# First mixer's weights cast into their slots, a seventh weight slot, and other loads and casts rescheduled

## The edit

Slots: a seventh weight slot (`fw6`, in memory that the first two jobs leave free after the first conditioning sums) serves jobs 0 and 1 in the order of `RING7`, and casts in job 0 run seven chunks ahead. Mixer weights: each of the eight is cast by GpSimd directly into the slot that the first mixer reads, SyncE writes it back to the scratch tensor, and only mixers 1 to 7 load it from there. The casts move from job 1 to the end of job 1 and jobs 2 and 3. Casts of the second feed-forward block's weights: four go to job 1. One conditioning vector (3) moves from job 0 to job 1 and the later ones are moved closer. Residuals of job 1: the last four of eight move from the "g" steps to the "o" steps of job 2. The clearing of `carry` moves to "o" step 11 of job 2.

```diff
+RING7 = (3, 4, 6, 0, 1, 5, 2)
...
-        (3, [(0, "o", 12), (0, "o", 14), (0, "o", 16), (0, "o", 18)], (0, "o", 20), (0, "o", 21)),
-        (5, [(1, "g", 4), (1, "g", 6), (1, "g", 8), (1, "g", 10)], (1, "g", 11), (1, "g", 12)),
...
+        (3, [(1, "g", 3), (1, "g", 5), (1, "g", 6), (1, "g", 8)], (1, "g", 9), (1, "g", 10)),
+        (5, [(1, "g", 10), (1, "g", 11), (1, "g", 12), (1, "g", 14)], (1, "g", 15), (1, "g", 16)),
...
-MIX_CASTS = {(1, 1): "F", (1, 5): "V", (1, 9): "G", (1, 13): "Q", (1, 17): "Y", (1, 20): "K", (1, 32): "O0", (3, 2): "O1"}
-CASTS = {2: (28, 31), 3: (8, 14, 24), 4: (2, 8, 14, 24), 5: (2, 8, 14, 24), 6: (2, 8, 14, 24)}
+MIX_CASTS = {(1, 36): "F", (1, 40): "V", (2, 6): "G", (2, 18): "K", (2, 29): "Q", (2, 32): "Y", (3, 2): "O0", (3, 18): "O1"}
+MIX_BACK = {(2, 8): "F", (2, 11): "V", (2, 17): "G", (2, 25): "K", (3, 1): "Q", (3, 5): "Y", (3, 9): "O0", (3, 25): "O1"}
+MIX_AFTER = dict(Q="F", Y="V", O0="G", O1="Q", F="Y", V="O0", G="O1", K="K")
+CASTS = {1: (3, 8, 13, 18), 3: (8, 14, 24), 4: (8, 14, 24), 5: (8, 14, 24), 6: (2, 8, 14, 24)}
...
-RES_AT = {1: (1, 7, 12, 18), 2: (1, 4, 6, 9, 11, 14, 16, 19)}
+RES_AT = {_j: (1, 7, 12, 18) for _j in range(2, NJ)}
+RES_AT.update({0: (1, 4, 6, 9, 11, 14, 16, 19), 1: (1, 6, 11, 16)})
+RES_OUT = {0: 4, 2: 5, 4: 6, 6: 7}
...
+        fw.append(at("fw6", [128, 2048], BF16, R + 32768))
...
-                    slot = ("fw", p % (6 if j < 2 else 5))
+                    slot = ("fw", RING7[p % 7] if j < 2 else p % 5)
...
-                if c < 6:
-                    k = (5, 6, 7, 7, 7, 7)[c]
+                if c < 7:
+                    k = (5, 6, 7, 7, 7, 7, 7)[c]
                     G_.wait_ge(d_stg[k].h, 16)
-                    if c == 5:
-                        G_.wait_ge(s_acc, 16)
+                    if c in (2, 5):
+                        G_.wait_ge(s_acc, {2: 8, 5: 16}[c])
                 else:
-                    free, value = released(0, c - 6)
+                    free, value = released(0, c - 7)
                     G_.wait_ge(free, value)
-                    G_.wait_ge(WB[c - 6][0], WB[c - 6][1])
+                    G_.wait_ge(WB[c - 7][0], WB[c - 7][1])
...
-                n = 8 * MGW[g]
-                G_.dma_start(out=wm_s[MG[g], :, 0:n], in_=wm_d[MG[g], :, 0:n]).then_inc(d_wm[g], 16)
+                t, land, _ = MW[0, g]
+                if g in "FVGK":
+                    G_.wait_ge(s_acc, 16 * 8 + 4 * ("FVGK".index(g) + 1))
+                else:
+                    used, value = dict(Q=(s_pf, 4), Y=(s_pv, 4), O0=(s_pg, 4), O1=(s_qk, 4))[g]
+                    G_.wait_ge(used, value)
+                    G_.wait_ge(MIX_KEPT[MIX_AFTER[g]][0], MIX_KEPT[MIX_AFTER[g]][1])
+                G_.dma_start(out=t[:].rearrange("p k c -> p (k c)"), in_=wm_d[MG[g], :, 0:8 * MGW[g]]).then_inc(land, 16)
...
+            def store_mw(name):
+
+                t, land, value = MW[0, name]
+                SP.wait_ge(land, value)
+                SP.dma_start(out=wm_s[MG[name], :, 0:8 * MGW[name]], in_=t[:].rearrange("p k c -> p (k c)")).then_inc(MIX_KEPT[name][0], 16)
```

More of the change, by code:

```diff
@@ L111 @@
     MOD_FIN[_fin] = _v
+MOD_LOAD = {(0, "g", 5): 4}
+for _ph, _j, _steps in (("g", 0, (10, 11, 12, 13)), ("o", 0, (23,)), ("g", 1, (0, 1, 3, 5, 7, 8, 10, 12, 13, 14, 16, 18, 19, 20)), ("o", 1, (0, 3, 5, 8, 11))):
+    for _s in _steps:
+        MOD_LOAD[_j, _ph, _s] = 1
 PE_AT = dict(qk=(0, 11), qkT=(3, 11), sc=(4, 11), pv=(6, 11), feat=(6, 11), k2T=(7, 11), st=(8, 11), rs=(9, 11), ro=(12, 11),
@@ L235, in build @@
         d_wf2 = [sem("cast_wf2_%d" % i) for i in range(4)]
[L236 to L239, removed]
+        d_back = [Land(sem("back_wm%d" % i)) for i in range(4)]
+        d_cast = [Land(sem("cast_wm%d" % i)) for i in range(4)]
+        MIX_SLOT = dict(F=0, V=1, G=2, K=3, Q=0, Y=1, O0=2, O1=0)
+        MIX_LAND = {g: d_cast[i].next() for g, i in MIX_SLOT.items()}
+        MIX_KEPT = {g: d_back[i].next() for g, i in MIX_SLOT.items()}
+        d_fw = [Land(sem("fw%d" % i)) for i in range(7)]
+        d_fp = [Land(sem("fp%d" % i)) for i in range(7)]
+        d_wb = [Land(sem("wb%d" % i)) for i in range(7)]
         d_stg = [Land(sem("stg%d" % i)) for i in range(8)]
@@ L383, in build @@
             d_stg[c].next()
-        WB = {c: d_wb[c % 6].next() for c in range(NCHUNK)}
+        WB = {c: d_wb[c % 7].next() for c in range(NCHUNK)}
         mod_land = {}
@@ L485, in build @@
                 s_ = (7 * m + k) % 3
-                MW[m, name] = (mw[s_],) + d_mw[s_].next()
-            MW[m, "K"] = (mk,) + d_mk.next()
+                MW[m, name] = (mw[s_],) + (d_mw[s_].next() if m else MIX_LAND[name])
+            MW[m, "K"] = (mk,) + (d_mk.next() if m else MIX_LAND["K"])
         CS = [d_cs.next() for m in range(NB)]
@@ L933, in before @@
                         T = T0 + t
+                        if T == 0:
+                            A.wait_ge(s_zero, 1)
                         A.wait_ge(s_qk, T + 1)
@@ L969, in before @@
                     if t is not None:
+                        if T0 + t == 0:
+                            A.wait_ge(s_zero, 2)
                         A.wait_ge(s_kT, T0 + t + 1)
@@ L977, in before @@
                         else:
-                            A.wait_ge(s_zero, 1)
+                            A.wait_ge(s_zero, 2)
                         A.activation(out=Sb[:, 0, :], in_=carry[:, t, :], func=AF.Copy).then_inc(s_sb, 1)
@@ L1032, in load_weights @@
             def load_weights(m, mn, h):
-                if m is not None and h in (3, 35):
+                if m and h in (3, 35):
                     name, used, value = {3: ("O0", s_pg, 4 * m + 4), 35: ("O1", s_qk, 4 * m + 4)}[h]
@@ L1039, in load_weights @@
                         load_mw(mn, name, used, value)
-                if mn is not None and h in (58, 64):
+                if mn and h in (58, 64):
                     name, used, value = {58: ("Q", s_pf, 4 * mn + 4), 64: ("Y", s_pv, 4 * mn + 4)}[h]
@@ L1045, in load_mw @@
                 t, land, _ = MW[m, name]
-                if m == 0:
-                    A.wait_ge(d_wm[name], 16)
+                if m == 1:
+                    A.wait_ge(MIX_KEPT[name][0], MIX_KEPT[name][1])
+                    if name in "FVGK":
+                        A.wait_ge(MIX_KEPT[MIX_AFTER[name]][0], MIX_KEPT[MIX_AFTER[name]][1])
                 A.wait_ge(used, value)
@@ L1241, in attn_norm @@
                     V.wait_ge(X2S[T - 4][0], X2S[T - 4][1])
+                if T == 0:
+                    V.wait_ge(OB[1, 1, 0][1], OB[1, 1, 0][2])
                 V.wait_ge(s_at, T + 1)
@@ L1282, in state @@
                 else:
-                    V.wait_ge(s_zero, 1)
+                    V.wait_ge(s_zero, 2)
+                    V.wait_ge(OB[1, 1, 1][1], OB[1, 1, 1][2])
                 for n in range(8):
@@ L1470, in residuals @@
             def residuals(j, f):
-                if j and f in RES_AT[NBK[j - 1]]:
-                    k = RES_AT[NBK[j - 1]].index(f)
+                if j and f in RES_AT[j - 1]:
+                    k = RES_AT[j - 1].index(f)
                     out_res(j - 1, k // 4, k % 4)
@@ L1581, in dve @@
                     mods(j, "o", s)
+                    if j == 2 and s in RES_OUT:
+                        out_res(1, 1, RES_OUT[s] - 4)
         def pool():
@@ L1641, in pool @@
                 x_root(0, tt)
-            for c in range(6):
+            for c in range(7):
                 cast(c)
@@ L1666, in pool @@
                     roots(j, 2 * f + 1)
-                    if j == 0 and f + 6 < NCHUNK:
-                        cast(f + 6)
+                    if j == 0 and f + 7 < NCHUNK:
+                        cast(f + 7)
                     if (j, f) in MIX_CASTS:
@@ L1676, in pool @@
                     G_.wait_ge(s_up, GI[2, NF - 1, 0])
-                    for s_ in (0, 1, 2, 3):
-                        G_.wait_ge(OB[1, 1, s_][1], OB[1, 1, s_][2])
                     for t in vbe:
                         G_.memset(t[:], 1.0)
-                    G_.memset(carry[:], 0.0)
                     G_.memset(PTs[:], 0.0).then_inc(s_zero, 1)
@@ L1694, in pool @@
                     if (j, NF + s) in MIX_CASTS:
-                        if i == 0:
+                        if j > 1:
                             G_.wait_ge(s_chunk, CI[j, nn, ci - 1])
                         else:
-                            G_.wait_ge(s_out, OI[j, nn, 0, 3])
+                            G_.wait_ge(s_out, OI[1, 0, 1, 3])
                         cast_mixer(MIX_CASTS[j, NF + s])
                     if NF + s in CASTS.get(j, ()):
-                        free, value = released(j, NF + s)
+                        free, value = (s_out, OI[1, 0, 1, 3]) if j == 1 else released(j, NF + s)
                         G_.wait_ge(free, value)
                         cast_second()
-                    if j == 0 and i == 1 and NF + 6 * nn + ci + 6 < NCHUNK:
-                        cast(NF + 6 * nn + ci + 6)
```

(35 more changed lines are left out.)

## The computation

```python
D_MODEL = 1024; BATCH = 8; SEQ = 4096; D_FF = 2816
...
def _swiglu(h, w_in, w_out):
    gate, up = jnp.split(h @ w_in, 2, axis=-1)
    return (jax.nn.silu(gate) * up) @ w_out
...
c_act = jax.nn.silu(c)
mod = (c_act @ w_cond[layer] + b_cond[layer])[:, None, :]  # (B,1,9D)
sh1, sc1, gt1, sh2, sc2, gt2, sh3, sc3, gt3 = jnp.split(mod, N_MOD, axis=-1)
# macaron half-step FFN 1
h = _rmsnorm(x, norm_pre[layer, 0]) * (1.0 + sc1) + sh1
y = _swiglu(h, ffn_w_in[layer, 0], ffn_w_out[layer, 0])
x = x + FFN_RES_WEIGHT * gt1 * _rmsnorm(y, norm_post[layer, 0])
# parallel head-group token mixing (attention window + gated recurrence)
h = _rmsnorm(x, norm_pre[layer, 1]) * (1.0 + sc2) + sh2
y = _token_mixer(h, w_mix_in[layer], w_mix_out[layer], attn_sinks[layer],
                 lower_bounds[layer], hgrn_gnorm[layer], cos, sin)
x = x + gt2 * _rmsnorm(y, norm_post[layer, 1])
# macaron half-step FFN 2
h = _rmsnorm(x, norm_pre[layer, 2]) * (1.0 + sc3) + sh3
y = _swiglu(h, ffn_w_in[layer, 1], ffn_w_out[layer, 1])
x = x + FFN_RES_WEIGHT * gt3 * _rmsnorm(y, norm_post[layer, 2])
```

## Where the time went without the edit

| what | before |
|---|---|
| time of the kernel, median of 3 runs | 2490.54 us (2488.97 to 2529.09) |
| time of the profiled execution | 2514.03 us |
| its span, on the slowest core (core 6) | 2513.0 us |
| spans of the eight cores | 2485.0, 2480.7, 2481.3, 2482.3, 2480.7, 2484.4, 2513.0, 2511.3 us |
| mean granted TensorE clock of the cores | 0.993, 0.994, 0.994, 0.999, 0.999, 0.995, 0.986, 0.986 |
| TensorE matmuls busy, core 6 | 2438.2 us (97%) |
| VectorE / ScalarE / GpSimd busy, core 6 | 55% / 37% / 8% |
| DMA moved, core 6 | 545.20 MB, mean 217 GB/s |

### Profiler output for the unedited kernel

One profiled execution on the slowest core, in us unless ns is written; L12 is line 12 of the kernel. 1 busy time (PEld: TensorE's weight loads), 2 busy tenths in 40 slices (PEclk: granted clock), 3 DMA queues, 4 the chain that ended last, 5 costly groups with the idle time before them and its releaser, 6 DMA issues.

```text
span 2513.0 us, 41549 instructions; the slowest of 8 cores (2480.7 to 2513.0 us)
## 1 busy us (share of the span) xinstructions
PE 2438.2 (97%) x13057; PEld 1169.3 (47%) x13314; DVE 1389.2 (55%) x2535; ACT 926.5 (37%) x1649; POOL 206.2 (8%) x292
## 2 busy tenths in 40 slices
PE   4999999999899999999999999999999999999998
PEld 2444444444444444444444444444444444444444
DVE  5752446545278377287386386386486475434243
ACT  2311221222444545445445445444444434222221
POOL 1001100000010110111101100100101001000000
PEclk9999889999999999999999999999999999999999
DMA  9999768869799889889889756666655755865653
GB/s 264 231 254 242 221 144 223 228 169 302 217 235 247 226 208 254 231 199 268 227 207 257 218 188 209 210 194 211 217 200 189 228 166 176 278 216 189 218 192 122
DMA packets 136306, 545.20 MB, mean 217 GB/s; under 512 B 16416, under 2 KB 18720, under 8 KB 123552
## 3 DMA queue, kind: packets, MB, share of 16 engines
q1 hardware_dynamic: 120688, 440.20, 54.7%
q0 software_dynamic: 6192, 43.00, 12.7%
q10 hardware_dynamic: 9216, 59.33, 7.7%
HBM read 516.78 MB, written 94.37 MB: 243 GB/s over the span
## 4 chain that ended last, share of the span: by engine, by line
PE 87%; DMA 7%; DVE 2%; issue 2%; ACT 0%; SPq 0%; DVEq 0%; POOL 0%; ACTq 0%; POOLq 0%
PE psum_all L598 22%; PE psum_all L558 21%; PE psum_all L574 21%; PE psum_all L627 4%; PE psum_all L724 4%; PE psum_all L620 4%; DMA wf_s<-fw 3%; PE psum_all L636 2%; DMA fw<-w_ffn 2%; PE psum_all L504 2%; DMA stg<-w_cond 1%; PE psum_all L638 1%; DVE Sf L1291 1%; DMA fw<-wf_s 1%; PE psum_all L612 1%
## 5 line engine op out<-in xcount | busy, mean ns | idle before, releaser
L598 PE MATMUL psum_all<-fw,act 128*128 128x512 bf16 x2252 | 539.8, 387 | 17.0 <-DMA fw<-w_ffn 5.0
L558 PE MATMUL psum_all<-hF,fw 128*128 128x512 bf16 x2240 | 543.8, 384 | 4.3 <-issue 1.3
L574 PE MATMUL psum_all<-hF,fw 128*128 128x512 bf16 x2234 | 543.7, 384 | 3.8 <-issue 1.3
L906 ACT ACTIVATE tg<-psum_all 128x512 f32<-128x512 f32 x352 | 209.9, 596 | 712.6 <-PE psum_all L558 695.3
L1174 DVE SCALAR_TENSOR_TENSOR tg<-tg,psum_all 128x512 f32<-128x512 f32 x352 | 240.7, 684 | 288.4 <-ACT tg L906 285.7
L598 PEld LDWEIGHTS psum_all<-fw,act 128*128 128x128 bf16 x2288 | 222.4, 99 | 284.4 <-issue 67.9
L558 PEld LDWEIGHTS psum_all<-hF,fw 128*128 128x128 bf16 x2288 | 220.5, 99 | 261.0 <-issue 34.9
L574 PEld LDWEIGHTS psum_all<-hF,fw 128*128 128x128 bf16 x2288 | 220.0, 99 | 260.3 <-issue 33.1
L1180 DVE SCALAR_TENSOR_TENSOR act<-tg,psum_all 128x512 bf16<-128x512 f32 x352 | 241.0, 685 | 81.2 <-PE psum_all L574 75.2
L1191 DVE TENSOR_TENSOR ob<-psum_all,G 128x512 f32<-128x512 f32 x112 | 74.8, 686 | 144.0 <-ACT tg L913 143.1
L913 ACT ACTIVATE tg<-psum_all 128x512 f32<-128x512 f32 x128 | 75.8, 599 | 197.0 <-PE psum_all L598 180.2
(11 more groups left out here) (162 smaller groups left out, 2389.2 us busy)
## 6 DMA issues: line engine op xcount, KB each, us to landing
fw<-wf_s SPq DMA_DIRECT2D x320, 512.0 KB, 6.9
mw<-wm_s ACTq DMA_DIRECT2D x53, 1024.0 KB, 9.7
fwe<-wf_s SPq DMA_DIRECT2D x96, 512.0 KB, 4.4
stg<-w_cond SPq DMA_DIRECT2D x36, 1024.0 KB, 15.7
xre<-x SPq DMA_DIRECT2D x40, 512.0 KB, 12.4
wf_s<-w_ffn POOLq DMA_DIRECT2D x17, 1024.0 KB, 15.3
fw<-w_ffn POOLq DMA_DIRECT2D x32, 512.0 KB, 13.9
wf_s<-fw SPq DMA_DIRECT2D x32, 512.0 KB, 20.4
```

The costliest lines, as they stand in the source:

```text
L558: mt = P.matmul(bank(b), lhsT=w3[:, kk, 0:128], rhs=h[:, kk, :], start=(kk == 0), stop=(kk == 7))
L574: mt = P.matmul(bank(b + 1), lhsT=w3[:, kk, 128:256], rhs=h[:, kk, :], start=(kk == 0), stop=(kk == 7))
L598: mt = P.matmul(bank(tt), lhsT=acts[i][:, f, tt * 128:(tt + 1) * 128], rhs=wt[:, (f - f0) * 512:(f - f0 + 1) * 512], start=(f == 0), stop= ...
L906: A.activation(out=tg[(gi - 1) % 2][:], in_=bank(2 * (p % 2)), func=AF.Tanh, scale=0.5).then_inc(s_tanh, 1)
```

## Timing with the edit

About level: a run takes 0.39% less time than it did.

The changed kernel took 2480.76 us (median of 7 runs) against 2489.76 us of the kernel before, which was timed beside it (median of 7 runs): a ratio of 0.9961, 95% interval 0.9951 to 0.9972, some 9 us faster. Some of these runs were disturbed by a lower clock on a whole die; the ratios leave them out, the medians are of all runs.

A forecast was written before the change was run, and what follows sets the result against it. TensorE was taken to bound the kernel, its matmuls busy for 97% of the span. The terms 5.0 + 2.2 - 1 = 6.2 us, taken from 2490.5 us, gave 2484.3 us; predicted 2484 us, range 2475 to 2493 us.

The forecast's parts named there:

- the slot cycle: Job 0's weight slots: write-back 20.4 us plus cast 13.3 us, 33.7 us, against 41.4 us for six chunks; slower transfers just fail.
- a seventh adds 6.9 us of slack: Job 0: one more weight slot gives 6.9 us of slack, so TensorE's 5.0 us wait for a cast chunk should go.
- the first term: Job 0: TensorE's wait for a cast chunk was expected to go, a gain of 5.0 us.
- Core 0 waited 4.5 us there and kept its clock: Job 0's wait for a cast chunk: core 0 at 1.00 after 4.5 us, so no gain from the clock was counted.
- the second term: Passage from job 1 to the first mixer: half of 4.5 us of waits for reloaded chunks saved, 2.2 us.
- 1 us for new waits: Single SyncE queue, now also holding write-backs: new waits were expected to give back about 1 us.
- The way to a slower kernel: Jobs 2 or 3: mixer write-back or cast delays chunks, 5 us more stop, slowest core at 0.81; about 2523 us.

## Looking back

### Why the prediction was right, and where it was not

**Outcome.** The forecast was 2484 us (2475 to 2493), 6 us faster; measured were 2480.76 us, 9 us faster, ratio 0.9961 (0.9951 to 0.9972). The main cause: in the kernel before, TensorE waited 2.4 to 5.0 us in job 0's down projection for a weight chunk that was cast late, as the cast has to wait for the slot's write-back, and on six of the eight cores it ran at a lower clock for a while behind that wait. That stretch took 86.5 to 91.1 us before (101.5 and 101.9 us on two cores that were granted 0.81 in that execution) and 81.6 us on every core after, 1.7 us of it being work moved elsewhere.

Two edits of the change remove this wait, each by itself. With the seventh slot alone on the kernel before, no core waited, the stretch fell to 84.0 to 85.0 us, and the kernel was 0.25% faster. With the conditioning vectors moved alone, so that four 1 MB pieces no longer load between 170 and 225 us, write-backs there landed in 14.1 instead of 21.2 us (median, one core) and the stretch fell to 81.6 to 82.6 us. The whole change without the slot ran as fast as with it (2480.54 us, ratio 0.9961), and without both the wait was back (2485.02 us, ratio 0.9987). With the slot but without the vectors' move it was not run. So it is shown that the removed wait is the cause and that the slot can be spared; whether the vectors' move could be spared instead stays open. Nor is it shown that the change gains more than the slot alone: the intervals of the two ratios overlap (0.9951 to 0.9972 and 0.9964 to 0.9986), and the median core of the profiled execution took 2478.8 us with the whole change and 2477.6 us with the slot alone.

**Right: the wait in job 0 was the thing to win, and the slot cycle is too long for six slots.** The prediction set a cycle of write-back and cast against the 41.4 us of six chunks; the chain of waits shows cycles of 44.1, 45.0 and 39.5 us. It reached this only by supposing transfers slower than its medians, 33.7 us; at that time the four conditioning pieces are in flight, and write-back and cast have medians of 21.2 and 15.7 us on one core, and the write-backs in core 6's chain took 27.0 to 33.5 us.

**Half of it: "a seventh adds 6.9 us of slack, so I expect the 5.0 us wait to go".** With the slot alone the wait does go, as forecast. But the prediction's sum never mentions the moved vectors, which do the same. That move has a second side: alone it made the kernel 0.29% slower (1.0029), as job 1 then holds its pieces beside the casts of the mixer weights, and job 1's down projection grew from 83.3 us to between 91.4 and 95.8 us.

**Mis-sized: the first term, 5.0 us.** It was the wait of one core (the others waited 2.4 to 4.5 us), and it left out the clock. "Core 0 waited 4.5 us there and kept its clock" was read from a window that begins at 270 us; in narrower windows core 0 has 0.50 from about 222 to 228.5 us. The median stretch fell from 89.4 to 81.6 us, which is 7.8 us, or 6.1 us without the moved matmuls. And since this loss differs from core to core, the slowest core gains more than the median one: a core's span was 2477.8 to 2489.9 us before (17 executions, median 2483.9) and 2474.0 to 2479.7 us after (5 executions, median 2477.9).

**Not found: the second term, 2.2 us at the passage to the first mixer, less 1 us for new waits.** Job 2 took 142.5 us on TensorE after the change, 142.7 us before. Its waits for reloaded chunks changed their place, not their size: 3.8 us before, all in the down projection, and 3.4 us after, 2.1 to 3.0 us of it in the gate/up steps (means and range over the cores). By the mixer weights, casts and residuals without the vectors' move and with six slots, job 2 was 3.4 us shorter and the kernel 0.13% faster (0.9987); with the vectors moved and six slots job 2 took 139.9 us, with seven 142.5 us. So the passage has the gain that the prediction counted, and more, and the seventh slot takes it back. Why the slot costs 2.6 us in job 2 stays open. The kernel's ratio is the same with six and seven; the median core took 2476.3 us with six (4 executions) and 2477.9 us with seven (5). The 1 us for the SyncE queue was not measured by itself.

**What the mixer part is for, which the prediction did not see.** It makes room. Vectors moved but mixer casts and residuals as before: 0.29% slower than before with six slots, 0.16% with seven. All moved: 0.39% faster. All but the residuals, with six slots: 0.16% slower, with job 2 at 152.2 us. In bytes, the change of the mixer weights' path saves little: those moved by the DMA engines stay at 545.20 MB, with 7.86 MB less read from HBM (516.78 to 508.92 MB).

The Trainium skill, "DMA: Bandwidth & Descriptors", section "Issuing engines are not separate DMA queues", says that transfers started by the scalar, sync or gpsimd engine end up on the same 16 DMA engines and interleave. The traces agree: with the vectors moved alone, SyncE issued twelve conditioning pieces instead of seven between 310 and 440 us, and the mixer casts that GpSimd issued there landed after 14.8 instead of 11.5 us.

**The way to a slower kernel.** The forecast named write-backs or casts of mixer weights that hold up chunks in job 2. With all eight residual additions of job 1 left in job 2's gate/up steps (and six slots) this happened: TensorE waited 9.9 us in job 2 for reloaded chunks instead of 1.9 us (means over the cores), and the kernel took some 13 us longer. With four of them moved it did not.

### What to carry to other kernels

Where the DMA engines are full, moving a transfer out of one crowded stretch only pays if the stretch that takes it is emptied too: measure each part alone and together, since here parts that were worth +0.29% and -0.13% alone gave -0.39% together. Those three figures are for six slots. Before adding a buffer against a late transfer, look at what else is in flight at that time: taking 4 MB out of the way removed the same wait as the buffer did, though by itself the buffer gained 0.25% and the move cost 0.29%. When two edits remove the same wait, take each out of the whole in turn before one is called the cause. And read the clock in windows of a few us around a wait: a stall of TensorE costs its own length and, on some cores, as much as half of it again.

### What the hardware did that I had not expected

One wait, in eight cores, had three sequels: nothing (core 4 after 2.4 us and core 3 after 2.7 and 1.4 us, clock 1.00 throughout), half speed for some 2 to 5 us (core 0 the longest, 0.50, 1.2 GHz), and on cores 6 and 7, in this execution, a mean of 0.81 through all of 240 to 380 us, for some 28 us more than the others by the end. The Trainium skill, "TensorE: Matmul & The Clock Gate", section "Seeing it yourself", tells of a peak-current limit that takes a whole die to 13/16 of the clock, 0.81, once three of its cores run dense matmuls. The value agrees, the extent does not: all eight cores had matmuls running for most of the span at a mean of 0.986 or more, and in the stretch at 0.81 cores 4 and 5 of the same die stayed at 1.00, so here the measurement decides. That execution took 2514.03 us, and most others of the same kernel 2486 to 2491 us; what brings it on was not tried.

Moving 4 MB out of a stretch of 55 us shortened the median landing of the write-backs in it by a third (21.2 to 14.1 us), though the DMA share read full (1.01 and 1.00 in the window from 170 to 220 us) both before and with the vectors moved: at full share the landing time still tells of the load, the share does not. Only at the end of the stretch does the share show it, 0.09 from 220 to 225 us with the vectors moved.
